# Hybrid decoder layer: attention's output transposes moved inside a convolution segment, and the first chunk's weight loads reordered

## The edit

In `order_conv` the item `c1` is split in two, `c1` (product C) and `cX` (product X). `oT` for query block `qb - 1` is no longer placed ahead of `PV` of unit (qb, 1), but right behind the next `c1` from that unit's step on, or, in the step of unit (qb, 3), behind a `B` if that comes first. The adaLN pieces of the first chunk stand at fixed segments (`ADA_BEHIND`), and `load_list` loads conv blocks 0, 1 and 2 and then one piece behind each conv block from 2 to 7. In the list of before, a piece stood behind blocks 0, 1, 3, 4, 5 and 6.

```diff
+ADA_BEHIND = {(2, 0): ("adaT", 4), (3, 1): ("adaT", 5), (4, 0): ("adaT", 6), (5, 1): ("adaT", 7), (6, 1): ("adaG", 0), (7, 0): ("adaG", 1)}
...
-            segs.append([("c1", j, gi)] + ([late] if late else []))
+            segs.append([("c1", j, gi), ("cX", j, gi)] + ([late] if late else []))
             segs.append([("B", j, gi)])
             late = ("U", j, gi)
-    adas = [("adaT", u) for u in range(4, 8)] + [("adaG", u) for u in range(2)] if ci == 0 else []
...
+        if 2 <= k < nstep - 1 and att[k - 2][1] == 1 and att[k - 2][0] > 0:
+            turn = att[k - 2][0] - 1
+        last_chance = 2 <= k < nstep - 1 and att[k - 2][1] == 3
         for seg in here:
-            out += seg
+            for item in seg:
+                out.append(item)
+                if turn is not None and (item[0] == "c1" or (last_chance and item[0] == "B")):
+                    out.append(("oT", turn))
+                    turn = None
         if 2 <= k < nstep - 1:
-            qb, hk = att[k - 2]
-            if hk == 1 and qb > 0:
-                out.append(("oT", qb - 1))
-            out.append(("PV", qb, hk))
-        if adas and here and here[-1][0][0] == "B" and here[-1][0][2] == 1:
-            out.append(adas.pop(0))
+            out.append(("PV",) + att[k - 2])
+        for seg in here:
+            if ci == 0 and seg[0][0] == "B" and seg[0][1:] in ADA_BEHIND:
+                out.append(ADA_BEHIND[seg[0][1:]])
...
-        for item in order_conv(ci):
-            if item[0] == "c1" and item[2] == 0:
-                out.append(("wcv", ci, item[1]))
-            if item[0] in ("adaT", "adaG"):
-                out.append(item)
+        ada = list(ADA_BEHIND.values()) if ci == 0 else []
+        for j in range(8):
+            out.append(("wcv", ci, j))
+            if ada and j >= 2:
+                out.append(ada.pop(0))
...
+                    elif item[0] == "cX":
+                        j, gi = item[1:]
+                        g0, n, kind = groups[gi]
+                        wv = wview(KOF[("wcv", ci, j)], 3072, "p (k t n) -> p k t n", k=8, t=3)
                         take(3)
                         proj8(3, n, lambda kb: wv[:, kb, 2, :], lambda kb: hT[:, kb, g0:g0 + n]).then_inc(
                             S["pe_cX"], tick("pe_cX", ci, j, gi))
```

More of the change, by code:

```diff
@@ L144, in order_conv @@
         done = want
+        if 2 <= k < nstep - 1 and att[k - 2][1] == 1 and att[k - 2][0] > 0:
+            turn = att[k - 2][0] - 1
+        last_chance = 2 <= k < nstep - 1 and att[k - 2][1] == 3
         for seg in here:
-            out += seg
-        if 2 <= k < nstep - 1:
-            qb, hk = att[k - 2]
-            if hk == 1 and qb > 0:
-                out.append(("oT", qb - 1))
-            out.append(("PV", qb, hk))
-        if adas and here and here[-1][0][0] == "B" and here[-1][0][2] == 1:
-            out.append(adas.pop(0))
+            for item in seg:
+                out.append(item)
+                if turn is not None and (item[0] == "c1" or (last_chance and item[0] == "B")):
+                    out.append(("oT", turn))
+                    turn = None
+        if 2 <= k < nstep - 1:
+            out.append(("PV",) + att[k - 2])
+        for seg in here:
+            if ci == 0 and seg[0][0] == "B" and seg[0][1:] in ADA_BEHIND:
+                out.append(ADA_BEHIND[seg[0][1:]])
     out.append(late)
     out.append(("oT", att[-1][0]))
-    assert not adas
+    assert turn is None
     return out
```

## What the kernel has to compute

```python
h = _rmsnorm(x, norm1_g) * (1.0 + sc1) + sh1          # sh1, sc1, g1, ... = silu(c) @ w_ada + b_ada
proj = h @ w_in
b_gate, c_gate, xa, q, k, v, ga, gb = jnp.split(proj, cuts, axis=-1)
u = c_gate * xa
uc, new_conv = _causal_conv(u, conv_buf, conv_w)      # depthwise, width 3
ya = (b_gate * uc) @ w_conv_out
o, k_state, v_state = attend(q, k, v, attn_sinks)     # window 128, 4 key heads x 4 query heads
yb = o @ w_attn_out
mixed = jax.nn.sigmoid(ga) * ya + jax.nn.sigmoid(gb) * yb
x = x + g1 * (mixed @ w_mix_out)
...                                                   # second norm (sh2, sc2), ConvFFN, g2
```

## Where the time went without the edit

| | |
|---|---|
| time, median of 3 runs | 1408.91 us |
| lowest, highest | 1407.08, 1502.28 us |
| profiled execution, its own time | 1409.52 us |
| its span, slowest core (core 1) | 1408.0 us |
| spans of the eight cores | 1391.5 to 1408.0 us |
| TensorE (PE) busy | 1256.0 us, 89% |
| VectorE (DVE) busy | 762.1 us, 54% |
| ScalarE (ACT) busy | 654.2 us, 46% |
| mean granted TensorE clock, core 1 | 0.976 of full speed |

### Its profile

How to read it: one execution, slowest core, us unless ns; L and a number is a source line. 1 busy time by engine, 2 the same in 40 slices (tenths; PEclk the granted TensorE clock), 3 DMA queues, 4 the chain that set the end, 5 groups by cost and what they waited for, 6 DMA issues and landing times.

```text
span 1408.0 us, 28350 instructions; the slowest of 8 cores (1391.5 to 1408.0 us)
## 1 busy us (share of the span) xinstructions
PE 1256.0 (89%) x8997; PEld 719.8 (51%) x8997; DVE 762.1 (54%) x1594; ACT 654.2 (46%) x1489; POOL 116.0 (8%) x297
## 2 busy tenths in 40 slices
PE   1687889899999999988999899999979989969997
PEld 1354555454555545655556465544555545535443
DVE  1355873226566435788422666644548822546644
ACT  3434763115654544577511654452427631455522
POOL 1010110001010000011000010000101100001000
PEclk9998999999999999999999999999979999989999
DMA  9767576863798567731375465455993247457554
GB/s 178 149 116 112 86 109 114 126 120 67 117 160 143 96 147 166 179 69 30 87 137 102 85 98 103 76 113 104 193 205 70 54 83 132 91 96 130 105 109 114
DMA packets 38464, 160.86 MB, mean 114 GB/s; under 512 B 8048, under 2 KB 11120, under 8 KB 30192
## 3 DMA queue, kind: packets, MB, share of 16 engines
q0 software_dynamic: 29648, 127.97, 55.0%
q1 hardware_dynamic: 8672, 31.07, 7.5%
HBM read 277.03 MB, written 13.89 MB: 207 GB/s over the span
## 4 chain that ended last, share of the span: by engine, by line
PE 46%; DVE 20%; issue 11%; ACT 11%; DMA 9%; DVEq 1%; ACTq 0%; POOL 0%; POOLq 0%; SPq 0%
PE ps L452 33%; PE ps L813 7%; DVE B_sb L1496 5%; DVE C_sb L1491 5%; ACT ge L1081 4%; DMA ring<-wmg_t 3%; DVE mx L1351 2%; DVE xl L1348 2%; DMA ring<-wadaT_t 2%; DMA ring<-wcv_t 2%; ACT sg L974 1%; DMA ring<-wq_t 1%; DMA xl<-xin 1%; ACT hT L879 1%; PE ps L642 1%
## 5 line engine op out<-in xcount | busy, mean ns | idle before, releaser
L452 PE MATMUL ps<-hT,ring 128*128 128x512 bf16 (+2 forms) x4544 | 755.2, 324 | 55.2 <-DVE arena L1503 12.0
L452 PEld LDWEIGHTS ps<-hT,ring 128*128 128x128 bf16 x4544 | 412.2, 99 | 373.1 <-issue 113.8
L813 PE MATMUL ps<-ring,arena 128*128 128x512 bf16 x748 | 164.4, 379 | 2.5 <-DMA ring<-wdn_t 1.4
L1448 DVE TENSOR_TENSOR C_sb<-ps,sg 128x512 bf16<-128x512 f32 (+2 forms) x96 | 51.4, 536 | 175.5 <-PE ps L452 173.8
L1081 ACT ACTIVATE ge<-B_sb 128x512 bf16<-128x512 bf16 (+2 forms) x132 | 66.7, 505 | 168.9 <-DVE B_sb L1496 168.8
L1046 ACT ACTIVATE sg<-ps 128x512 bf16<-128x512 f32 (+2 forms) x96 | 45.1, 473 | 197.8 <-PE ps L452 148.1
L452 PE MATMUL ps<-arena,ring 128*128 128x512 bf16 (+2 forms) x768 | 125.8, 317 | 0.0
L1503 DVE TENSOR_TENSOR arena<-ps,ge 128x512 bf16<-128x512 f32 (+2 forms) x132 | 70.7, 536 | 100.7 <-ACT ge L1081 97.3
L813 PEld LDWEIGHTS ps<-ring,arena 128*128 128x128 bf16 x748 | 72.4, 98 | 88.4 <-issue 4.3
L974 ACT ACTIVATE sg<-xl,mneg 128x256 bf16<-128x256 f32 (+1 forms) x256 | 106.8, 490 | 6.1 <-POOL mneg L1631 6.0
L452 PEld LDWEIGHTS ps<-arena,ring 128*128 128x128 bf16 x768 | 70.1, 98 | 48.2
(11 more groups left out here) (141 smaller groups left out, 1107.8 us busy)
## 6 DMA issues: line engine op xcount, KB each, us to landing
ring<-wup_t POOLq DMA_DIRECT2D x66, 512.0 KB, 7.2
ring<-wmg_t POOLq DMA_DIRECT2D x24, 1024.0 KB, 10.4
ring<-wcv_t POOLq DMA_DIRECT2D x24, 768.0 KB, 9.6
ring<-wdn_t POOLq DMA_DIRECT2D x12, 1024.0 KB, 9.7
x<-xin SPq DMA_DIRECT2D x17, 512.0 KB, 14.5
y<-x SPq DMA_DIRECT2D x17, 512.0 KB, 6.4
ring<-wadaT_t POOLq DMA_DIRECT2D x8, 1024.0 KB, 15.9
ring<-wq_t POOLq DMA_DIRECT2D x6, 1024.0 KB, 9.6
```

The lines of the kernel that those rows point to most:

```text
L452: ins = e.matmul(ps[:, b, 0:n], lhsT=lhs(kc), rhs=rhs(kc), start=(kc == 0), stop=(kc == 7))
L813: ins = e.matmul(ps[:, tt, 0:512], lhsT=AR[:, jf, tt * 128:(tt + 1) * 128], rhs=wv[:, jf - a, :], start=(jf == 0), stop=(jf == NJF - 1))
```

## Forecast, written ahead of the run

TensorE was taken to bound the kernel where the change acts. Transposes 14 us plus conv block 1's load 11, less 2 for a late piece, gave 23 us: 1408.9 to 1386 us, range 1378 to 1402.

## Measured

The kernel now needs 0.83% less time.

| | before | changed |
|---|---|---|
| time, median | 1409.88 us (4 runs, 1407.08 to 1502.28) | 1397.41 us (4 runs, 1395.19 to 1398.87) |
| ratio, 95% interval | | 0.9917 [0.9892, 0.9941] |
| span of the slowest core in the profiled execution | 1408.0 us | 1393.6 us |
| spans of the eight cores | 1391.5 to 1408.0 us | 1381.6 to 1393.6 us |
| mean clock of a die's median core | 0.976, 0.976 | 0.981, 0.982 |

The kernel became 0.8% faster, 11.7 us of 1409.9 by the ratio, where 23 us had been forecast. The medians of before rest on all runs, one of them at 1502.28 us; the ratio leaves disturbed runs out. The forecast range, 1378 to 1402 us, holds the time; the size of the gain is half of what was said.

The account below looks back on a forecast made before the run.

Parts of the forecast that it names:

- A conv block loaded over its neighbour: First chunk: block 1 can't be issued before block 0's last use; loading three blocks ahead saves 11 us of 11.3.
- a modulation (adaLN) piece that comes late: First chunk: pieces now fall due between halves of a block; 2 us of loss counted for one late piece.
- VectorE's evacuation of the gate pieces: TensorE's waits for VectorE to evacuate the gate pieces, 4.2 us, stay as they were; counted as 0.
- the 9 forecast: First chunk's loads: 11 us of waiting for conv block 1 gone, less 2 us for a late modulation piece.
- The transposes: All chunks: output transposes moved behind a segment's first product, so later products cover ScalarE's output copy; 14 of 16.3 us saved.
- would shorten the span almost in full: Convolution and attention stretches: TensorE runs its list in order, so a wait removed there shortens the span almost fully.
- The way to a slower kernel, six loads each a landing late: Respaced pieces and blocks queued behind them come six times 9.6 us late, about 1442 us; slower by over 2%: 0.03.

## Afterwards

### Why the gain came, and why it was half of the forecast

The main cause of the measured gain is the load order of the first chunk. With the loads and pieces reordered alone and the transposes where they were, the kernel took 1399.57 us, 11.2 us less than before (ratio 0.9921 [0.9898, 0.9944]); the full change gave 11.7. Below, a chunk's conv stage is its stage of convolution and attention together, from the first score matmul to the last output transpose, and "mean" is over the eight cores of the profiled execution.

- **A conv block loaded over its neighbour: the mechanism was right, its size met in part by luck.** The forecast said that conv block 1 could only be issued once block 0 had had its last use, so TensorE waited for a whole landing, and that loading ahead would take 11 us of waiting away, less 2 us for a modulation (adaLN) piece that comes late, with nothing for VectorE's evacuation of the gate pieces. With the loads alone reordered, waits for conv weights fell from 9.5 to 1.4 us (mean; the forecast had taken the slowest core's 11.3), waits for modulation pieces rose by 2.8 us, and waits for the evacuation by 0.8 us in that stage and 2.1 us over the kernel. These terms come to 4.5 us in the stage, half of the 9 forecast. Left out of the forecast were two gains. One is the waits of 2.4 us for the gate stage's first weights, gone to 0.1. The other is the clock: on the kernel of before every core had one stretch of 10.2 to 13.7 us at 0.5 of the clock, 1.2 GHz, which began inside the 7.5 to 10.7 us wait and outlasted it by 3.5 to 5.8 us. Core 1's stretch (its length, busy us of PE, PEld, DVE, ACT, POOL; granted clock, DMA share, GB/s), and the first matmuls behind the wait, in the columns of time, engine and operation:

```profile
104.40:118.00 13.60, 5.07 (x12) 1.75 (x13) 1.38 (x2) 0.60 (x1) 0.66 (x3) 0.50 0.99 142
```

```profile
112.94 6.11 PE L452 MATMUL ps<-hT,ring 128*128 128x512 bf16 x16 [10.47 <-DMA ring<-wcv_t]
```

In the changed kernel the same sixteen matmuls came without the wait, at full clock:

```profile
100.66 3.63 PE L463 MATMUL ps<-hT,ring 128*128 128x512 bf16 x16
```

  So the wait cost 10.5 us and the half clock behind it 2.5 us more (6.11 less 3.63). The mean time at half the clock in the first conv stage fell from 12.4 us to 2.6 with the loads alone and 3.4 with the full change. The Trainium skill says the same of idle gaps from DMA waits ("TensorE: Matmul & The Clock Gate", HAM oscillation): the array is slow again for the work right behind them. The trace agrees by those 6.11 us. That the neighbour's place is the cause was tried on the kernel of before with only two entries of the load list swapped, so that block 1 lay clear of block 0 and block 2 over block 1: the wait stood ahead of block 2 instead (9.9 us, mean), and the kernel took 1406.9 us, 3.4 us less (ratio 0.9976 [0.9955, 0.9996]). In all, loads were forecast at 9 us and gave 11.2.

- **The transposes, forecast at 14 of 16.3 us: the step that failed.** The forecast said that the second product and the value product would cover ScalarE's copy of the outputs, and that a wait taken from TensorE would shorten the span almost in full, since TensorE was 94% busy in a window of the second chunk against 57% for VectorE. The waits for that copy did fall by 9.8 us, from 16.3 to 6.5. But the move alone, with the old loads, was worth 4.2 us (ratio 0.997 [0.9957, 0.9982]), and on top of the new loads 0.5 us by the ratios, which is not clear of noise. In the second chunk, where the transposes are all that differs, five cores of before kept the full clock and took 116.8 us, and the changed kernel took 116.8 to 116.9: nothing was won. Two things were wrong. First, the window of 190 us held 91 us of that stage and 99 us of the stages behind it. In the stage itself VectorE is busy for 97.4 of 116.8 us, 83%, close to TensorE's 88%, and the two hand work to each other in every attention unit: VectorE's row maximum lets the softmax start, and its division frees the one bank of the value product. A TensorE that waits less at one of these meets VectorE at the next; over the kernel waits for the division rose from 8.7 to 13.3 us. Second, the copy stands behind the step's softmax in ScalarE's list, and that softmax waits for VectorE, so bank 4 stays taken: in one block the transposes ended at 639.78 us, the softmax had begun at 639.38 after 0.46 us of waiting for the row maximum, and the copy began at 641.36. The Trainium skill states that ScalarE's queue is strictly first in, first out ("PSUM — Partial Sum Buffer", Engine vs sequencer instructions), and that row agrees.

- **Shown by taking load off VectorE.** With the row maximum taken over 32 instead of up to 256 columns of each head, the second chunk's conv stage took 116.1 us with the transposes in their old place and 112.2 us behind the first product. The same move that gave nothing gave 3.9 us, with VectorE busy for 75.4 us of that stage, and the kernel took 1385.68 instead of 1406.77 us (one run each; the loads of the first chunk differ between these two as well). Taking load off VectorE without moving the transposes brought that stage only 0.7 us; there TensorE still waited 7.0 us for the output copy. Neither does much alone there. The shorter row maximum lightens VectorE and also shortens the way from the scores to the softmax; which of the two lets the gain through is not told apart.

- **The way to a slower kernel, six loads each a landing late: did not come.** Late loads cost 1.8, 1.8 and 0.7 us in the changed kernel's first conv stage (conv blocks, transposed pieces, gate pieces; mean).

- **Where the forecast and the sum part.** By the ratios, loads gave 11.2 instead of 9 and the transposes on top of them 0.5 instead of 14: 11.7 instead of 23 us. In the traces the first chunk's conv stage was 7.8 us shorter, the way from it to the down-projection 2.1, the second chunk's conv stage 0.5 and the third's 1.1 us (mean). The 0.5 us are clock: three cores of before had a stretch of 3.4 us at half of it. The 1.1 us are not, since the half-clock time there rose from 8.2 to 8.8 us.

What stays open: whether the 6.5 us still lost at the output copy can be had by another place of it in ScalarE's list. It wasn't tried.

### What to carry to other kernels

Read busy shares from a window that is exactly one stage; an engine that looks half idle across two stages may be near its limit in the one that matters. A wait removed from the leading engine need not be worth its full size where another engine trades work with it step by step: here the move was worth nothing in a stage with VectorE 83% busy, and 3.9 us with VectorE at 67%. A load plan should be read as places: here a block that lay over its neighbour cost one landing and the slow clock after it, and moving one load only moved that wait to the next pair.

### What the runs showed of the hardware

On all eight cores a single wait of 7.5 to 10.7 us went with a stretch of 10.2 to 13.7 us at half the clock, which began 0.8 to 2.4 us into the wait. This stretch went where the wait went: when the swap of two loads moved the wait to block 2, it began at 116.7 to 119.2 us instead of 101.3 to 105.1, and took 6.8 to 13.7 us. In the reordered kernel, without that wait, only stretches of 3.4 or 6.8 us, or none, were left in the first conv stage. In the second chunk's conv stage, with waits of at most 1.6 us, five of the eight cores kept the full clock throughout before the change, and all eight after it.
